# Identity products whose result nobody reads, issued by TensorE ahead of its waits

### Which function is being tuned?

```python
# first block
h = rms_norm(x, norm1_g);  y = h @ w_in            # q, k, v, p
a = swa_attention(q, k, v, ...)                    # banded softmax attention, 8 heads of 64
b = pool_mixer(p, pool_w, pool_scale)              # trailing means, then one 128x128 product per group
x = x + concat(a, b) @ w_out
h2 = rms_norm(x, norm2_g)
x = x + peer(h2, wq, subkeys, u_tab, v_tab)        # per row 8 heads x 16 experts: gather u and v rows,
                                                   # gelu(u . h2) * gate, weighted sum of v rows
# second block
u = rms_norm(x, attn_pre_norm);  proj = u @ w_in_2
attn = moba_attention(rope(q), rope(k), v)
hl = rg_lru(causal_conv(x_lru));  y_lru = (hl * gelu(g_lru)) @ w_branch_lru
mix = (sigmoid(gate_attn) * (attn @ w_branch_attn) + sigmoid(gate_lru) * y_lru) @ w_out_2
x = x + rms_norm(mix, attn_post_norm)
u = rms_norm(x, mlp_pre_norm)
x = x + rms_norm(square(relu(u @ w_up)) @ w_down, mlp_post_norm)
```

### Which lines change?

A new function `keep_busy(count, bank)` issues `count` products of the identity with `causal` (128x128 by 128x256, float32) into a bank of PSUM. It is called at eleven places in TensorE's program, 59 products in all. The wait for `const_ready` moves ahead of the first product and the wait for `proj_evac` ahead of the one for `pdiff_done`.

```diff
+            def keep_busy(count, bank):
+                for _ in range(count):
+                    pe.matmul(banks(bank)[:, 0:SEQ], ident[:], causal[:], start=True, stop=True)
...
+            pe.wait_ge(const_ready, 6)
+            keep_busy(6, 6)
             pe.wait_ge(cst_ld, 32)
             pe.matmul(banks(7)[0:HEADS, 0:REL_N], rel_sb[:], onehot[:], start=True, stop=True).then_inc(rel_mm, 1)
-            pe.wait_ge(const_ready, 6)
+            keep_busy(4, 6)
             for t in range(NT):
                 transposes(0, t)
+            keep_busy(5, 6)
             pe.wait_ge(rel_cp, 1)
...
             for g in range(4):
+                if g == 0:
+                    pe.wait_ge(proj_evac, 4)
+                    keep_busy(6, 0)
                 pe.wait_ge(pdiff_done, g + 1)
                 if g == 0:
-                    pe.wait_ge(proj_evac, 4)
                     pe.wait_ge(pool_ld, 32)
...
             pe.wait_ge(s_evac, 2)
+            keep_busy(11, 7)
             pe.wait_ge(pool_evac, 8)
...
             row_products_by_tile([(W_OUT + 4 + c, c) for c in range(4)], rows_of_yT, heads_ready)
-            for t in range(NT):
-                transposes(1, t)
+            transposes(1, 0)
+            keep_busy(6, 3)
+            transposes(1, 1)
+            keep_busy(1, 7)
...
+            keep_busy(7, 6)
             transposes(2, 1)
+            keep_busy(3, 6)
...
             row_products_by_tile([(W_OUT2 + c, c) for c in range(4, 8)], rows_of_yT, merged)
-            for t in range(NT):
-                transposes(3, t)
+            keep_busy(6, 3)
+            transposes(3, 0)
+            keep_busy(8, 3)
+            transposes(3, 1)
+            keep_busy(2, 7)
             pe.wait_ge(gated_evac, 16)
```

### What did one profiled run look like?

The page is one execution under the profiler, slowest core; times in us unless marked ns, Lnnn a source line. Parts: engine busy times, 40 slices in busy tenths (PEclk is TensorE's granted clock), DMA queues, the critical chain, the costliest instruction groups (busy, mean ns, idle before and its releaser), DMA issues.

```text
span 1298.8 us, 14817 instructions
## 1 busy us (share of the span) xinstructions
PE 1069.6 (82%) x4960; PEld 729.6 (56%) x4960; DVE 816.2 (63%) x1533; ACT 457.8 (35%) x966; POOL 734.7 (57%) x446
## 2 busy tenths in 40 slices
PE   5878498887776777777777787899999998899997
PEld 4757444443232323223222232698988996888996
DVE  2547688885866758667576556315343667768877
ACT  4454333222121121211212113444666334444442
POOL 5525555663443534434345342387587975788884
PEclk9988799999999999999999999899999999899999
DMA  7523699999999999999999997354344554565552
GB/s 244 189 65 99 264 421 420 421 420 421 421 409 421 415 419 410 420 421 402 423 421 415 418 415 310 132 186 153 114 147 145 163 173 136 163 194 188 185 186 90
DMA packets 65809, 372.00 MB, mean 286 GB/s; under 512 B 7592, under 2 KB 8720, under 8 KB 32656
## 3 DMA queue, kind: packets, MB, share of 16 engines
q0 software_dynamic: 36864, 268.45, 50.0%
q1 hardware_dynamic: 27696, 97.81, 22.9%
q10 hardware_dynamic: 1184, 4.88, 1.1%
HBM read 369.53 MB, written 1.06 MB: 285 GB/s over the span
## 4 chain that ended last, share of the span: by engine, by line
PE 41%; DMA 32%; DVE 15%; ACT 5%; issue 4%; POOL 2%; ACTq 0%; DVEq 0%; POOLq 0%
DMA arena<-in_peer_uv,idx_all 32%; PE ps L1169 10%; PE ps L1170 10%; PE ps L1171 10%; PE ps L1361 9%; DVE arena L996 4%; POOL w_hl L336 1%; ACT prob L536 1%; DVE yT L1142 1%; PE ps L1396 1%; DVE xT L726 1%; ACT xT L400 1%; DVE arena L1140 1%; ACT w_hl L393 1%; DVE sp L768 1%
## 5 line engine op out<-in xcount | busy, mean ns | idle before, releaser
L1361 PE MATMUL ps<-arena,prob 128*128 128x512 f32 x1024 | 485.5, 619 | 163.1 <-ACT prob L536 161.5
L336 POOL TENSOR_TENSOR w_hl<-ring,w_hl 128x1024 fp32r<-128x1024 f32 x178 | 449.0, 2530 | 200.8 <-ACT w_hl L393 199.5
L350 POOL DMA_INDIRECT arena<-in_peer_uv,idx_all x256 | 284.2, 1110 | 347.4 <-PE ps L1361 331.6
L1361 PEld LDWEIGHTS ps<-arena,prob 128*128 128x128 f32 x1024 | 189.6, 195 | 452.0 <-ACT prob L536 255.8
L996 DVE CUSTOM_DVE_ANT_0 arena<-arena,xn 128x1024 f32<-128x1024 f32 x256 | 321.7, 1258 | 182.1 <-DMA arena<-in_peer_uv,idx_all 179.4
L1169 PE MATMUL ps<-xT,w_hl 128*128 128x256 f32 x864 | 249.5, 289 | 9.5 <-DVE xT L726 4.7
L1170 PE MATMUL ps<-xT,w_hl 128*128 128x256 f32 x864 | 246.8, 286 | 0.0
L1171 PE MATMUL ps<-xT,w_hl 128*128 128x256 f32 x864 | 246.6, 285 | 0.0
L393 ACT ACTIVATE w_hl<-ring 128x1024 fp32r<-128x1024 f32 x178 | 187.7, 1058 | 124.3 <-PE ps L1171 120.8
L531 ACT ACTIVATE gel<-acts 128x2 f32<-128x2 f32 x128 | 26.0, 203 | 435.1 <-DVE acts L996 435.1
L1169 PEld LDWEIGHTS ps<-xT,w_hl 128*128 128x128 f32 x864 | 168.3, 195 | 12.0 <-issue 8.3
(11 more groups left out here) (201 smaller groups left out, 961.2 us busy)
## 6 DMA issues: line engine op xcount, KB each, us to landing
ring<-in_weights SPq DMA_DIRECT2D x178, 512.0 KB, 3.4
arena<-in_peer_uv,idx_all POOLq DMA_INDIRECT x256, 13.6
arena<-in_rg_weights ACTq DMA_DIRECT2D x1, 2048.0 KB, 7.5
x<-in_x SPq DMA_DIRECT2D x2, 512.0 KB, 4.8
bias<-rel_scratch SPq DMA_DIRECT2D x1, 1024.0 KB, 5.3
arena<-in_subkeys SPq DMA_DIRECT2D x1, 1024.0 KB, 7.2
out_x<-x ACTq DMA_DIRECT2D x2, 512.0 KB, 2.6
arena<-in_inv_cnt SPq DMA_DIRECT2D x1, 512.0 KB, 4.7
```

The lines of the kernel that those rows point to most:

```text
L336: pool.tensor_tensor(w_hl[:, n % SPLIT, 1, :], ring[:, n % RING, :], w_hl[:, n % SPLIT, 0, :].bitcast(F32), ALU.subtract).then_inc(w_lo, 1)
L350: pool.indirect_dma_start(uv_ring[:, n % GRING, :], None, A["peer_uv"], bass.IndirectOffsetOnAxis(idx_all[:, h, c:c + 1], 0))\
L1361: j = pe.matmul(banks(2 + 2 * t + half), diag[:, n % GRING, :], uv_ring[:, n % GRING, D + half * 512:D + (half + 1) * 512], start=(h == 0 ...
```

### How long did it take before?

| what | before |
|---|---|
| median of the runs | 1296.67 us |
| profiled execution, its own time / its span | 1300.57 us / 1298.8 us |
| TensorE busy, matmuls | 1069.6 us (82%) |
| VectorE busy / GpSimd busy | 816.2 us (63%) / 734.7 us (57%) |
| mean granted clock of TensorE over the span | 0.963 |
| granted clock 0.50 in whole slices of 2 us, within | 60 to 74, 110 to 116, 144 to 164, 824 to 829, 1100 to 1112 us |
| first weight product (128x512, L1169) starts at | 18.69 us; a new one each 0.43 us, and each 0.23 us from about 24 us on |
| chain that ended last, by engine | PE 41%, DMA 32%, DVE 15%, ACT 5%, issue 4%, POOL 2% |

### What was expected?

The prediction took TensorE, at half clock after its waits for VectorE, to bound what follows, and the DMA-bound gathers only to shift. Gains summed to 9.0 us, less 1 for other waits: 1288.7 us, range 1284.5 to 1295.0.

### Faster or slower?

New time over old: 0.9977, so close to no change.

| | before | after |
|---|---|---|
| median | 1296.09 us (20 runs, 1294.23 to 1299.02) | 1293.03 us (20 runs, 1290.45 to 1296.14) |
| ratio, 95% interval | | 0.9977 (0.9969 to 0.9984) |
| mean granted clock of the profiled execution | 0.963 | 0.979 |

The account below looks back on a forecast made before the run.

Parts of the forecast that it names:

- The step that failed: Everywhere the change acts: VectorE releases TensorE, TensorE bounds what follows, and the work after the waits runs at half rate.
- Price of a filler: In the filled waits: 0.94 us at half clock, 0.47 us at full; 6 take 2.8 us, 8 take 3.8 us, and fit.
- Half-rate products behind the gathers: After the expert stage, products run at half rate from 824.64 to 829.89 us; full clock gains 2.5 us.
- Second transposes and half-rate products before the MLP: Before the MLP: transposes give 1.0 us and about four us of half-rate products 1.8, together 2.8 us.
- Transposes after the second norm: First block, second norm: only the transposes count, 1.0 us less at full clock; VectorE's own chain sets when the gathers start.
- Eleven fillers before the output projection: Slow stretch worth 1.9 us; fillers start at 65.6 us, partly at half clock, end near 72.3 us; net gain 1.2 us.
- Half-rate products at the start: At the start: four slow us worth 2, of which 1.5 us counted, as GpSimd's weight splits are close behind.
- The other side: Fillers run at 0.94 us and outlast their waits, 4 us or more before the output projection; near 1305 us; slower 0.08.
- Taking off 1 us for what reappears as other waits: Whole kernel: 1 us subtracted from the summed gains of 9.0 us for time that reappears as other waits.

### Why was the prediction wrong?

The change ended on the side that was forecast, 3.06 us faster (ratio 0.9977, 0.9969 to 0.9984), but at 1293.0 us where 1288.7 was predicted. A filler is one of the 65 added products of the identity, whose result nobody reads. A split is GpSimd's subtraction that makes the low part of a weight tile, about 2.4 us; it follows ScalarE's cast, which waits until TensorE has used a weight up. The main cause: at two of the places TensorE's full clock makes the splits come earlier and back to back, and there VectorE's short dependent operations decide what comes next, and each that meets a split ends only when the split ends. Ahead of the first gather this took back 2.0 us, in the first block of the MLP 2.6 us. What remained is mostly the place right behind the gathers.

**The step that failed** is the first sentence of the forecast, that TensorE bounds what follows its waits. It held behind the gathers. It did not hold before them, where VectorE's softplus chain (26 dependent operations of 128x8) leads to the first index, and not in the MLP, where VectorE prepares the hidden rows that TensorE multiplies next.

- **Price of a filler (0.47 us at full clock), and that six or eight fit their waits** (2.8 and 3.8 us): right. Six took 2.76 us behind the first transposes of the second norm, eight took 3.62 us ahead of the MLP, and none of those delayed the work behind it.
- **Half-rate products behind the gathers, worth 2.5 us**: right. From the first product behind the gathers to the first gate product it took 72.80 us in place of 75.64, 2.8 less, and with the ten fillers of this place alone the kernel was 2.3 us faster (ratio 0.9982, 0.9968 to 0.9996).
- **Second transposes and half-rate products before the MLP, worth 2.8 us**: wrong, and the largest miss. The transposes were faster by 0.9 us, which brought the first MLP product only 0.46 us closer to the products before the norm. The half-rate products behind it gave the forecast size: the products with the up weights in the first of four blocks took 23.1 us in place of 24.8. But that half rate had left VectorE room. At full clock five splits ran back to back for 12.26 us, VectorE's first hidden tile took 7.3 us in place of 1.4, TensorE waited 1.69 and 0.32 us for the last two tiles, and the products with the down weights took 24.36 us in place of 21.79, in both kernels that had all fillers. So the MLP took 190.4 us in place of 189.5. With VectorE's square of the hidden rows left out in both kernels, the fillers of this place made the kernel 3.65 us faster (1293.00 against 1296.65 us), of which 2.1 us show in the stages of the traces.
- **Transposes after the second norm, 1.0 us, while VectorE's own chain sets when the gathers start**: the chain was rightly named and wrongly taken as constant; and if it sets the start, a gain of TensorE ahead of it can't simply be added. TensorE reached its first query product 2.04 us earlier (0.4 us of it from here, the rest from the start and the output projection), the softplus chain met seven splits in place of six and took 20.1 us in place of 18.0, and the first gather was issued at 144.99 us, against 145.00 before. That the two times agree so well is chance. With only the fillers before the gathers the lead was 5.4 us, since the clock held better, the chain again met seven splits, and the first gather came 3.4 us earlier; and with no filler there at all it came once 2.9 us earlier, when the chain met five. With the chain moved to an earlier wait of VectorE, the fillers brought the first gather forward by 3.24 us (138.41 against 141.65 us), and they were worth 5.0 us in all (1288.70 against 1293.72 us).
- **Eleven fillers before the output projection, net 1.2 us**: 0.1 to 0.2 us in the trace of the full change. They waited for the second attention scores until 64.10 us, behind 4.08 us of idling, and ran at a granted clock of 0.50 until about 70 us, 7.6 us in all where 6.7 were counted on. VectorE had the pooled rows ready at 69.98 us, the projection began at 71.68: 1.7 us lost, against 1.9 gained behind it.
- **Half-rate products at the start, 1.5 us**: about right, and not steady. The first attention's scores began at 50.43 us in place of 51.93, though the clock still fell to 0.50 from about 19 to 22 us. With only the fillers before the gathers it held, and the scores began at 48.32 us. Over eight traces they began at 48.3 to 50.4 us with these fillers and at 50.9 to 52.1 us without.
- **The other side, fillers that run at half clock and outlast their waits**: it happened in one place, the output projection, and cost 1.7 us and not 4.
- **Taking off 1 us for what reappears as other waits**: this was the right item, with a size that was not worked out from any row. The rows of VectorE beside GpSimd's splits in the kernel before had it: 2.25 us for eight elements.

By stages, then: about 2.8 us behind the gathers, nothing from before them in this pair of traces, and about nothing from the MLP (1.7 and 0.46 gained, 2.6 lost), against 3.06 measured. The split between the places other than the first is read from single traces and from pairs of kernels. A kernel with the fillers before the gathers alone gave 0.9993 (0.9980 to 1.0007), which does not say whether they bring nothing or 2 us; how much of their lead reaches the end of the kernel in the mean stays open.

### What carries over to other kernels?

Filling TensorE's waits pays where TensorE alone sets what follows; before counting the half-rate time behind a wait, look at what a faster TensorE releases sooner, and whether VectorE's dependent operations run beside it. Small VectorE operations that take as long as a neighbour's large one are the sign: move such a chain into an earlier wait of VectorE, where nothing depends on its end (here 3.6 us without any filler, and it lets the fillers' gain through). Put fillers where they start right behind real work: the eleven that started after 4.08 us of idling ran at half clock for 5.9 us and were late themselves.

### What did the runs show of the hardware?

The granted clock after the same waits differs from run to run. In the second block TensorE waits for VectorE until 1029.91 us in the kernel before, for 2.00 us, and until 1023.98 us in the one after, for 1.97 us. The granted clock in the same stretch around it, before:

```profile
1028.00:1034.00 6.00, 4.09 (x24) 4.12 (x25) 2.09 (x3) 1.06 (x1) 6.00 (x2) 0.77 0.46 137
```

and after:

```profile
1022.00:1028.00 6.00, 4.03 (x34) 4.05 (x34) 2.59 (x4) 1.87 (x2) 6.00 (x2) 1.00 0.44 130
```
